# Layer-1 attention, output projection and MLP of a two-layer decoder step put into one block, with GpSimd normalizing the probabilities

**Profile.** One profiled execution on the slowest core, in us unless ns is written; L12 is line 12 of the kernel. 1 busy time (PEld: TensorE's weight loads), 2 busy tenths in 40 slices (PEclk: granted clock), 3 DMA queues, 4 the chain that ended last, 5 costly groups with the idle time before them and its releaser, 6 DMA issues. The chain is left out here.

```text
span 3148.9 us, 46429 instructions
## 1 busy us (share of the span) xinstructions
PE 2985.0 (95%) x18247; PEld 2631.4 (84%) x18247; DVE 1562.3 (50%) x3249; ACT 914.5 (29%) x1939; POOL 195.7 (6%) x244
## 2 busy tenths in 40 slices
PE   6998899999987999999999998899799999999998
PEld 6997688887876778989989987788688989989987
DVE  4556435435335764454444446555555344444456
ACT  3223324233323343111112114454433111111114
POOL 0000000000001101101101100000001101101100
PEclk9998899999998999999999999899899999999999
DMA  4003512444978762101101112210421111101111
GB/s 142 31 20 97 155 57 92 175 146 166 318 223 307 274 216 75 54 27 53 53 27 53 53 40 77 93 46 24 170 77 41 54 36 45 53 29 51 53 40 70
DMA packets 134425, 300.21 MB, mean 95 GB/s; under 512 B 15048, under 2 KB 63368, under 8 KB 133192
## 3 DMA queue, kind: packets, MB, share of 16 engines
q1 hardware_dynamic: 134280, 298.19, 28.1%
HBM read 260.65 MB, written 93.34 MB: 112 GB/s over the span
## 5 line engine op out<-in xcount | busy, mean ns | idle before, releaser
L2872 DVE TENSOR_TENSOR f_hT_lo<-f_h,f_hT_hi 128x384 fp32r<-128x384 f32 (+1 forms) x192 | 145.6, 758 | 544.7 <-ACT f_hT_hi L2779 541.2
L529 PE MATMUL g_ps_b<-g_w_hi,g_xT_hi 128*128 128x512 f32 x648 | 255.1, 395 | 2.2 <-DVE g_xT_lo L660 2.2
L529 PE MATMUL g_ps_b<-g_w_lo,g_xT_hi 128*128 128x512 f32 (+1 forms) x648 | 251.8, 391 | 0.0
L2856 POOL TENSOR_TENSOR f_h<-f_h 128x384 f32<-128x384 f32 (+1 forms) x192 | 152.9, 796 | 1281.2 <-ACT f_h L2774 1281.0
L529 PE MATMUL g_ps_b<-g_w_hi,g_xT_lo 128*128 128x512 f32 x576 | 225.3, 391 | 0.0
L2702 PE MATMUL wp_ps_t<-f_xT_hi,f_up_hi 128*128 128x384 f32 (+1 forms) x512 | 169.1, 330 | 3.5 <-DVE f_xT_lo L2642 1.9
L2702 PE MATMUL sp_ps_t<-f_xT_hi,f_up_hi 128*128 128x384 f32 (+1 forms) x512 | 169.7, 331 | 2.2 <-DVE f_xT_lo L2642 1.9
L2702 PE MATMUL sp_ps_t<-f_xT_lo,f_up_hi 128*128 128x384 f32 (+1 forms) x512 | 169.3, 331 | 0.0
L2702 PE MATMUL sp_ps_t<-f_xT_hi,f_up_lo 128*128 128x384 f32 (+1 forms) x512 | 169.1, 330 | 0.0
L2702 PE MATMUL wp_ps_t<-f_xT_lo,f_up_hi 128*128 128x384 f32 (+1 forms) x512 | 168.6, 329 | 0.0
L2702 PE MATMUL wp_ps_t<-f_xT_hi,f_up_lo 128*128 128x384 f32 (+1 forms) x512 | 168.5, 329 | 0.0
(11 more groups left out here) (554 smaller groups left out, 7369.3 us busy)
## 6 DMA issues: line engine op xcount, KB each, us to landing
w_group<-in_w_in_ab SPq DMA_DIRECT2D x9, 2048.0 KB, 11.2
sample_keys<-in_w_up SPq DMA_DIRECT2D x16, 1024.0 KB, 7.1
sample_keys<-in_w_down SPq DMA_DIRECT2D x16, 1024.0 KB, 5.0
wo<-in_w_up SPq DMA_DIRECT2D x16, 1024.0 KB, 7.1
wo<-in_w_down SPq DMA_DIRECT2D x16, 1024.0 KB, 5.0
out<-in_cache_dil_kv SPq DMA_DIRECT2D x8, 2016.0 KB
g_xn<-in_x_prompt SPq DMA_DIRECT2D x16, 512.0 KB, 4.2
sample_keys<-in_cache_dil_kv SPq DMA_DIRECT2D x8, 1024.0 KB, 7.7
```

What stands on the lines that cost most here:

```text
L529: last = pe.matmul(bank(n, "z", c)[0:w, 0:CHUNKS[c][0]], xp, wp, start=(k == 0 and q == 0), stop=(k == KT - 1 and q == len(passes) - 1))
L2856: pool.tensor_tensor(hs, hs, hs, ALU.mult).then_inc(squared.sem, 1)
L2872: last = dve.tensor_tensor(hT[par][1][:, f, t0:end], hs[:, 0:end - t0], as32(hT[par][0][:, f, t0:end]), ALU.subtract)
```

**Starting point.**

- time, median of 3 runs: 3149.15 us (3147.3 to 3156.35)
- profiled execution's own time: 3150.46 us
- its span: 3148.9 us, granted clock 0.974 in the mean
- TensorE busy: 2985.0 us (95%)
- VectorE, ScalarE, GpSimd busy: 1562.3, 914.5, 195.7 us
- attention tile in mid-stage: scores of its second eight heads end: 2120.6 us
- the same tile: VectorE's last reduction and sink step end: 2123.7 us
- the same tile: last exponential (of the sinks) ends: 2125.9 us
- the same tile: VectorE's copy of the second projection chunk ends: 2127.0 us
- the same tile: first probability transposes start: 2132.42 us
- VectorE, a weight unit's low part (128x2048): 2.29 us

**Computes.**

```python
D_MODEL = 1024; SEQ = 1024; DEC_BATCH = 8; DEC_SEQ = 8; DH = 64; H_C = 16; KV_C = 2; WIN_C = 128; D_FF = 4096
...
    # banded_attention, of a block of 128 queries and 256 keys
    m = jnp.maximum(jnp.max(s, axis=-1), sk)
    p = jnp.exp(s - m[..., None])
    den = jnp.sum(p, axis=-1) + jnp.exp(sk - m)
    o = jnp.einsum('nbhgqk,nbkhd->nbqhgd', p, vv) / den
...
    # layer 1
    mix_p = o.reshape(xp.shape[0], s_len, OUT_C) @ w_out_c[j]
    mix_s = swa_sample(q, k_all, v_all, sinks_c[j], n_past).reshape(...) @ w_out_c[j]
    xp = layer_norm(ALPHA * xp + mix_p, ln1_g[layer], ln1_b[layer])
    xp = layer_norm(ALPHA * xp + sq_relu_mlp(xp, w_up[layer], w_down[layer]), ln2_g[layer], ln2_b[layer])
```

**Change tried.** The windowed attention and the phase behind it become one block. The second phase is split into helpers (`load_w`, `weights`, `mix_out` and so on) that the first phase's engine programs call at their ends, and an `emit` that adds the rest; it uses the PSUM banks of the attention. The output weights are staged in places where weights or tiles are dead, and their loads are issued during attention. VectorE makes the denominators in two halves of eight heads, GpSimd multiplies the probabilities by their reciprocals before they are transposed, and the transposed outputs go to DRAM as they are, so "back" and the mix transposes of the prompt tiles are gone. The sample work is put between the first projections. In the mLSTM the first weights are split by halves of k, and its first tile's projection and second tile's input are put in another order. In layer 0 six tiles of the MLP's input are loaded at one point, behind the last `load_mix`.

```diff
 # attention: TensorE
-                    if attends(n - 1):
+                    if attends(n - 1) and not swa:
                         back(n - 1)
...
+                        if swa:
+                            pe.wait_ge(scaled, 2 * n + (4 * b + 3) // each // 8 + 1)
...
 # attention: GpSimd
+                for n in range(NT if swa else 0):
+                    w = P * spans(n)
+                    for part in range(2):
+                        hs = slice(8 * part, 8 * part + 8)
+                        pool.wait_ge(rden_ready, 2 * n + part + 1)
+                        pool.tensor_tensor(prob[:, hs, 0:w], prob[:, hs, 0:w],
+                                           rden[:, hs].rearrange("p (h o) -> p h o", o=1).broadcast_to([P, 8, w]), ALU.mult).then_inc(scaled, 1)
...
 # attention: VectorE
+                def denominators(n, part):
+                    o, hs = osb[n % 2], slice(8 * part, 8 * part + 8)
+                    dve.wait_ge(sink_done, 2 * n + part + 1)
+                    link(dve.tensor_tensor(rden[:, hs], o[:, H + 8 * part:H + 8 * part + 8], sk[:, hs], ALU.add))
+                    dve.reciprocal(rden[:, hs], rden[:, hs]).then_inc(rden_ready, 1)
...
                         if attends(n) and HALVES == 2:
                             maxima(n, 1)
+                            denominators(n, 0)
...
                             z_out(n + 1, c)
+                            if swa and c == 1 and attends(n):
+                                denominators(n, 1)
-                            if c == (2 if swa else 1):
+                            if c == (2 if swa else 1) and not (follow and n + 1 == NT):
                                 rope(n + 1)
...
+                    if follow and n + 1 == NT:
+                        rope(NT)
+                    if follow and n == NT - 1:
+                        follow["rest_of_weights"](dve, 0)
+                        follow["mix_rest"](dve, 0)
+                        follow["rest_of_weights"](dve, 1)
+            if follow:
+                follow["emit"](block)
...
 # attention: SyncE
+                    if swa:
+                        sp.dma_start(g["out"][n], oT[n % 2][:, :, :].rearrange("p u t -> p (u t)")).then_inc(o_stored[n % 2], 16)
+                        return
...
+                    if follow and n == 2:
+                        for c in range(2):
+                            sp.wait_ge(*lo_count(0, c, 1))
+                        for u in range(4):
+                            follow["load_w"](sp, u)
...
 # layer 1 behind attention: TensorE
-                sample_inputs()
-                mix_transposes(0)
-                sample_keys()
-                mix_transposes(1)
-                sample_scores()
                 for n in range(NTT):
                     project(n)
-                    if n + 2 < NTT:
-                        mix_transposes(n + 2)
+                    if n + 2 == NT:
+                        mix_transposes(NT)
...
-                    if n < 3:
-                        (sample_probs, sample_new_probs, sample_values)[n]()
+                    if n == 0:
+                        sample_inputs()
+                        sample_keys()
+                    if n == 1:
+                        sample_scores()
+                    if n == 2:
+                        sample_probs()
+                    if n == 3:
+                        sample_new_probs()
+                    if n == 4:
+                        sample_values()
...
 # layer 1 behind attention: VectorE
-                queries()
-                mix_rest(0)
-                rest_of_weights(0)
-                rest_of_weights(1)
-                rest_of_weights(2)
-                rest_of_weights(3)
-                mix_rest(1)
-                maxima()
-                sums()
+                rest_of_weights(dve, 2)
+                rest_of_weights(dve, 3)
+                mix_rest(dve, 1)
                 for n in range(NTT):
                     norm_tile(n)
+                    if n == 0:
+                        queries()
+                    if n == 1:
+                        maxima()
                     if n == 2:
+                        sums()
+                    if n == 4:
                         sample_out()
...
 # mLSTM
-                project(0, 0, (0,))
+                project(0, 0, (0, 1, 2))
                 x_transposes(0, -2, 0, 1)
-                project(0, 0, range(1, NCH))
+                project(0, 0, range(3, NCH))
...
-                nc.scalar.copy(w_high[c][:, :, :], w_raw[c][:, :, :]).then_inc(w_hi, 1)
+                for ks in halves_of_k:
+                    nc.scalar.copy(w_high[c][:, ks, :], w_raw[c][:, ks, :]).then_inc(w_hi, 1)
...
 # layer 0, sample_and_projection: SyncE
                         load_mix(NT)
+                        sp.wait_ge(*banks.full(BD - 1, "o"))
+                        for m in range(6):
+                            load_ahead(m)
+                            if m == 2:
+                                cfg["prefetch"](sp)
```

More of the change, by code:

```diff
@@ L440, in _ @@
                             load_x(n + 4)
+                        elif follow and n + 2 == N - 1:
+                            for m in range(2):
+                                sp.wait_ge(o_stored[m], 16)
+                                follow["load_mix"](sp, m)
+                    if follow and n == 2:
[3 more added lines that the diff above has]
+                            follow["load_w"](sp, u)
                     if n + 1 < N:
@@ L510, in back @@
                         pe.wait_ge(*banks.free(n, "o", b))
-                        transposes([oT[:, 4 * b + u, :] for u in range(4)], P, n, "back", b)
+                        transposes([oT[0][:, 4 * b + u, :] for u in range(4)], P, n, "back", b)
                 def project(n, c):
@@ L633, in _ @@
                         x_out(n + 2)
+                    if follow and n == NT - 1:
+                        act.wait_ge(*banks.full(NT, "z", NCH - 1))
+                        follow["weights"](act, 0)
                     if attends(n):
@@ L736, in maxima @@
                         dve.tensor_scalar(nmx[:, hs], mx, -SCALE, None, ALU.mult).then_inc(max_ready, 1)
-                    if swa and part == HALVES - 1:
-                        dve.wait_ge(max_ready, (index(n) + 1) * (H // 4))
-                        dve.tensor_tensor(sk[:, :], sinkb[:, :], nmx[:, :], ALU.add).then_inc(sk_ready, 1)
+                    if swa:
+                        dve.wait_ge(max_ready, index(n) * (H // 4) + 2 * part + 2)
+                        hs = slice(8 * part, 8 * part + 8)
+                        dve.tensor_tensor(sk[:, hs], sinkb[:, hs], nmx[:, hs], ALU.add).then_inc(sk_ready, 1)
                 def o_out(n):
[L742 to L755, removed]
+                    dve.wait_ge(*banks.full(n, "back", 0))
+                    dve.tensor_copy(osb[index(n) % 2][:, 0:512], bank(n, "back", 0)[:, :]).then_inc(banks.free(n, "back", 0)[0], 1)
+                def denominators(n, part):
[3 more added lines that the diff above has]
+                    dve.reciprocal(rden[:, hs], rden[:, hs]).then_inc(rden_ready, 1)
                 if swa:
@@ L1198, in _ @@
                 x_out(0, -4, 0)
-                round_weights(0)
-                round_weights(1)
+                for c in range(NCH):
+                    round_weights(c)
                 x_out(0, -2, 1)
-                for c in range(2, NCH):
-                    round_weights(c)
                 log_gate(0)
@@ L1336, in rest_of_weights @@
                 def rest_of_weights(c):
-                    dve.wait_ge(w_hi, c + 1)
-                    dve.tensor_tensor(w_low[c][:, :, :], w_raw[c][:, :, :], w_high[c][:, :, :].bitcast(F32), ALU.subtract).then_inc(w_lo, 1)
+                    for half, ks in enumerate(halves_of_k):
+                        dve.wait_ge(w_hi, 2 * c + half + 1)
+                        dve.tensor_tensor(w_low[c][:, ks, :], w_raw[c][:, ks, :], w_high[c][:, ks, :].bitcast(F32), ALU.subtract).then_inc(w_lo, 1)
                 def gates(n, par):
@@ L1433, in _ @@
                 rest_of_weights(1)
-                x_rest(0, -2, 1)
[L1435 to L1439, removed]
+                z_out(0, 0, (0, 1))
+                rest_of_weights(2)
+                rest_of_weights(3)
+                z_out(0, 0, (2,))
+                rest_of_weights(4)
+                x_rest(0, -2, 1)
+                z_out(0, 0, (3, 4))
                 gates(0, 0)
@@ L1565, in uses @@
         for n in range(NTT):
-            for half in range(2):
-                yield (n, "m", half), "t"
+            if n == NT:
+                for half in range(2):
+                    yield (n, "m", half), "t"
             for c in range(2):
@@ L1615, in window_sample_and_projection @@
         t = ln_tiles(sb)
-        psum = [ps(f"ps_{'ttyykkss'[b]}{b}") for b in range(8)]
+        prior_bank = (0, 1, 4, 5, 2, 3, 6, 7)
+        psum = [prior_psum[b] for b in prior_bank]
```

(90 more changed lines are left out.)

209 lines of the change are left out of this document (108 added, 101 removed).

**Predicted.** TensorE was taken to bound the kernel wherever the change acts. Layer 1's 17.7 + 6 + 8 + 8 - 11 = 29 us plus 5 and 5 elsewhere made about 39 us, 3149 to 3110; predicted 3111 us, range 3091 to 3133.

**Effect.** Faster: a run takes 1.2% less time than it did.

The kernel after takes 3111.56 us (median of 4 runs, 3109.57 to 3117.72) against 3149.41 us for the kernel before, run on the same chip: a ratio of 0.9881, 95% interval 0.9863 to 0.9899, so 1.2% faster. The profiled execution took 3109.57 us, with a span of 3107.8 us and a granted clock of 0.980 in the mean.

A forecast was written before the change was run, and what follows sets the result against it.

The forecast's parts named there:

- The border's idle time and clock: Layer 1, between windowed attention and projections: 17.7 us of TensorE idle time removed, about 6 us from sample scores at full clock.
- The wait for VectorE's low parts: Before layer 1's first projection: TensorE still waits for low parts of two weight units behind the last tile's copies, about 6 us.
- The two kinds of transposes: Layer 1: removing "back" from attention gains about 8 us, removing the mix transposes about 8 us.
- GpSimd, 4.6 us for half of a tile's probabilities: Windowed attention: each half takes about 4.6 us and just fits; 5 us lost on the last, shorter tile and contention.
- The mLSTM's start and layer 0's loads: Elsewhere: 5 of 13.1 us of waits go at the mLSTM's start, 5 of 9.9 us before layer 0's MLP.
- The way to slower: Windowed attention: GpSimd and VectorE share buffer access, halves over 8 us, TensorE stands, clock falls; about 3165 us; slower: 0.04.

**Why the prediction was right.**

The main cause of the measured 1.2% is that in layer 1 TensorE stands far less, and runs far less at a low clock, at the border between windowed attention and the output projection. The time from the last scores to the first projection product fell from 47.4 to 20.7 us, TensorE's idle time in it from 17.7 to 3.7 us, and its granted clock rose from 0.75 to 0.92. With GpSimd normalizing and the transposes gone, but two blocks, late weight loads and the sample work ahead of the projections as before, the kernel gained only 5.4 us and that border took 50.9 us; with all of layer 1's change it gained 25.5 us. The merged block is worth the 20 us between them: the border is 30 us shorter, and the sample work that moved makes the projections 10 us longer. How much of it is the missing barrier, how much the early loads and how much the order of the sample work stays open, since no run separates them; the waits that went are for loads issued behind the barrier, and for a copy behind such loads. The prediction named the border as the largest part, and 3111 us forecast stands against 3111.56 us measured. The mechanism was right; that the number is so close is partly luck, as errors cancelled.

- The border's idle time and clock, 24 us less 6 us for a wait that remains. That is 18 us, right in kind and a little small: the merged block measured 20 us. The wait for VectorE's low parts in front of the first projection was put at 6 us and was 1.1 us. In its place stand 2.6 us of waiting for GpSimd in the last attention tile and 3.4 us behind the first tile's projection, which end 0.8 us after VectorE starts to empty the banks; VectorE had waited 7.75 us for bias rows that are loaded late. That last wait was not foreseen. With those loads moved ahead, the stretch of the projections fell by 1.7 us, as VectorE then waited for the residual rows.
- The two kinds of transposes, "back" in attention and those of the mix in the projections, 8 + 8 us. This is the mis-sized term: the step that took each of the sixteen sets of eight transposes as about 1 us gained, from busy times. A set of "back" is 1.09 us busy and holds TensorE for 0.85 us from its first start to the next instruction's, so that is a small error. But an attention tile went from 29.07 to 28.5 us only, 0.56 us less, because the projection's wide products start every 234 ns in place of 227 ns in the new attention, for a reason that stays open; attention gained 4.1 us. Six sets of mix transposes went from the projections, which gained 4.7 us, about 0.8 us each. The other two went from the border, where TensorE waited anyway, and gave nothing. All of it with GpSimd's wait, without the merged block, is 5 us.
- GpSimd, 4.6 us for half of a tile's probabilities, just in time, 5 us lost. The multiply took 3.60 us, not 4.6, and no tile but the last waited: 2.6 us. The step that scaled 796 ns for a mean of 352 columns in proportion was wrong. The mean is 363 columns, since 128 of the 192 multiplies have 384 columns and 64 have 320. Above all, part of the time does not grow with the columns: 720, 835, 1898 and 3605 ns for 320, 384, 1024 and 2048 columns lie within some 10 ns of one line, about 0.19 us for each multiply and 1.67 ns for each column. In proportion the 0.19 us were counted again for every 363 columns.
- The mLSTM's start and layer 0's loads, 5 + 5 us. Both edits without layer 1 measured 11.7 us (7.2 to 16.1). The split is about 4 and 7.5 us by the means of four traces each; the second is more than the 5.9 us of the wait in that stretch, as the clock there rose as well (0.90 to 1.00 over the end of the stretch, behind the last sample scores, which fell from 49.4 to 41.1 us with the earlier loads alone).
- The way to slower, GpSimd at over 8 us for each half: it did not happen, as the multiply took 3.60 us in all fourteen full-width cases.

So layer 1 gave about 25 us where 29 was forecast, and the rest 11.7 us where 10 was. The two parts add up: 25.5 + 11.7 = 37.2 us against 37.5 us by the ratio of the kernel after, each with some 4 to 6 us of uncertainty.

**What to carry to other kernels.**

Read what a border between two phases costs from the last matmul that works at full rate to the first one that does so again, and count the clock with the idle time: here the cure was one block with loads issued early into buffers that are already dead and with the sample work behind the first projection, taken together. Size removed matmuls by the distance from their first start to the next instruction's start (0.85 us here, where they were 1.09 us busy), count only those that TensorE did not do while it would have waited, and then compare the period of the loop (0.56 us less): if it falls by less, something else in the loop has slowed. Before scaling a time to a larger shape, take two shapes of the same instruction, to see what does not grow with the size. When a wait is removed, look at what the next consumer needs at that moment: here a bias row, loaded late, stood where nobody had waited before.

**What the runs showed of the hardware.**

While GpSimd's multiply runs, one kind of VectorE instruction waits for its end and others run at their usual speed; which is hit depends on its operands. These are rows of VectorE and then of GpSimd from the timeline of the kernel after, in one attention tile:

```profile
2049.90 0.69 DVE L725 COPY c_qk<-c_ps_b 128x512 f32<-128x512 f32 x1 [2.41 <-PE c_ps_b L552]
2050.51 0.69 DVE L795 TENSOR_TENSOR c_rden<-c_o,c_sk 128x8 f32<-128x8 f32 x1
2051.23 0.20 DVE L796 RECIPROCAL c_rden<-c_rden 128x8 f32<-128x8 f32 x1
```

```profile
2047.57 3.60 POOL L687 TENSOR_TENSOR c_prob<-c_prob,c_rden 128x2048 f32<-128x2048 f32 x1 [20.95 <-DVE c_rden L796]
2051.52 3.60 POOL L687 TENSOR_TENSOR c_prob<-c_prob,c_rden 128x2048 f32<-128x2048 f32 x1 [0.34 <-DVE c_rden L796]
```

The copy from PSUM ran beside the multiply at its usual 0.69 us. The addition of eight columns from two SBUF tiles, 0.16 us when GpSimd is idle, ended at 2051.20 us, when the multiply had ended (2051.17 us). In all seven full-width tiles it ended 0.02 to 0.03 us behind the multiply. In the last tile the same addition took 1.85 us and ended at 2193.88 us, just behind the multiply that ran from 2190.25 for 3.60 us.

```profile
2190.75 0.69 DVE L728 TENSOR_TENSOR c_qk<-c_qk,c_ps_b 64x512 f32<-64x512 f32 x1
2192.03 1.85 DVE L795 TENSOR_TENSOR c_rden<-c_o,c_sk 128x8 f32<-128x8 f32 x1 [0.59 <-ACT c_sk L642]
```

The Trainium skill, "SBUF — State Buffer", Who interferes with whom, says that a VectorE instruction with two SBUF inputs contends with a GpSimd instruction that reads SBUF, while one with at most one SBUF input, outside the two-port modes, does not. The rows agree: the first row of the last pair, an addition with one input from SBUF and one from PSUM, ran beside the same multiply in 0.69 us, as it does elsewhere. The cost here is small. The second half of the denominators could not be formed until the first half's multiply was done, so the two multiplies of a tile followed each other with 0.34 us between them. GpSimd takes its two multiplies one after the other in any case; in mid-stage TensorE had work for that time, and in the last tile it waited 2.6 us for them.

GpSimd's multiply keeps its time with VectorE's copies beside it: 3.60 or 3.61 us in all fourteen full-width cases. With the multiplies of the MLPs it lies on one line, about 0.19 us and 1.67 ns for each column of 128 partitions.
